# ACT issues the stores of the values' output in the K and V stage of a two-layer decoder trunk

## The chip, the cores and the metric

One Trainium2 chip, one program on all 8 cores. Each core has five engines with a queue of instructions each: TensorE (PE), VectorE (DVE), ScalarE (ACT), GpSimd (POOL) and SyncE (SP), and DMAs can be issued from the queues of ACT, POOL and SP. The time is the device time of the slowest core, in microseconds (us); the median of the runs is compared.

## The reference, cut to what matters

The trunk has two layers. Between them one shared set of keys and values is computed from the residual stream, used by the second layer's attention and returned as outputs:

```python
kv_shift, kv_scale = jnp.split(silu_c @ p['w_ada_kv'] + p['b_ada_kv'], 2, axis=-1)
k_rows, v_rows = jnp.split(modulate(x, kv_shift, kv_scale) @ p['w_kv'], 2, axis=-1)
k_rows = rope(k_rows.reshape(B, T, DIL_HEADS, DIL_HD), positions)
v_rows = v_rows.reshape(B, T, DIL_HEADS, DIL_HD)
```

x has 1024 features, w_kv is 1024 x 2048, there are 16 heads of 64. Ahead of it stand an FFN, a gated linear attention and an FFN (layer 0); behind it FFN, dilated attention and FFN (layer 1).

## The kernel before

Each core works on one prompt of 2048 tokens and on 16 sample tokens. All five engines have programs written by hand, stage after stage: FFN 0, linear attention, FFN 1, **the K and V stage**, FFN 2, queries, attention, FFN 3. A wait (`wait_ge`) stands in an engine's queue ahead of the instruction that needs it, and everything behind it on that engine waits too.

The K and V stage has 16 rounds (`for r in range(16)` in `pe_kv`, `act_kv`, `dve_kv`, `pool_kv`, `sp_kv`). A round is one unit of keys (256 features by 512 tokens) and two tiles of values (128 tokens by 512 features; three in the last two rounds, two of these of the 16 sample tokens). What goes on in a round:

- PE: `pe_kv_k` (L2285) makes the keys' unit in two PSUM banks with 16 matmuls, then `pe_kv_v` (L2309) makes each tile of values in PSUM bank 6 or 7 in turn with 8 matmuls. A tile waits until ACT has emptied the bank of the tile two before it (`a_vo`).
- DVE: `dve_kv_rope` (L2401) multiplies both banks of keys by cosine and by sine (tile k_s); also parts of FFN 1's last LayerNorm.
- POOL: `pool_kv_o` (L2181) adds or subtracts these products into k_out, two halves, four buffers; `pool_kv_kout` (L2229) issues the store of each half to the output k_fm (256 KB). Then for each tile of values: `pool_kv_vb` (L2192) casts k_vo to bf16 (k_vst, four buffers), and `pool_kv_vscr` (L2246) issues its store to the scratch vscr (192 KB).
- ACT: `act_kv_vo` (L2350) copies a tile of values from PSUM to k_vo, four buffers; a buffer is written again only once its store to the output four tiles ago has landed (`d_vout`) and POOL has cast it (`g_vb`). `act_kv_kb` (L2357) turns a half of the keys into bf16 (k_st, six buffers). Further LayerNorm and modulation work (L748, L755) stands between the rounds.
- SP: for each round `sp_kv_vout` (L2240) for both tiles of values, k_vo to the output v_tm (256 KB each), and `sp_kv_kscr` (L2235) for both halves of keys, k_st to the scratch kscr (128 KB each), in one queue.

Behind the stage FFN 2 writes over the stage's buffers: its first product f_g (L1170, DVE) waits until every store of `d_vscr` (L1156) and `d_vout` (L1158) has landed, and its weights' loads on POOL wait for `d_kout`.

Of the kernel before, what the change touches and what calls it, by code (L numbers as in the profile page):

```python
# [39 lines left out]
def mk(ap, dims):  # L40
    return bass.AP(ap.tensor, ap.offset, [list(d) for d in dims])


def split_last(ap, a, b):
    d = list(ap.ap)
    st, c = d[-1]
    assert c == a * b
    return mk(ap, d[:-1] + [(st * b, a), (st, b)])
# [120 lines left out]
KV_R = [(2 * r_, 2 * r_ + 1) for r_ in range(14)] + [(28, 29, 30), (31, 32, 33)]  # L169
# [51 lines left out]
def build_program():  # L221
# [48 lines left out]
    def ps(name, shape, dt):  # L270
        return es.enter_context(nc.psum_tensor(name, list(shape), dt))[:]

    def sem(name):
        return es.enter_context(nc.semaphore(name))
# [25 lines left out]
    psF = ps("psF", [128, 8, 512], F32)  # L300
# [100 lines left out]
    p_ont = sem("p_ont")  # L401
    v_sr = sem("v_sr")

    v_vst1 = sem("v_vst1")
    p_kp = sem("p_kp")
    a_ks = sem("a_ks")
    p_sw = sem("p_sw")
# [28 lines left out]
    p_co = sem("p_co")  # L436
    v_crd = sem("v_crd")
    v_co = sem("v_co")
    v_ci = sem("v_ci")


    pre_w = [at("pre_w%d" % i, 16384 + i * 4096, [128, KC, 256], BF16) for i in range(NPRE)]
# [297 lines left out]
    def act_ln_x(e, li, lo, n, c):  # L740
        i = xn_no(li, lo, c)
        tb = ln_bufs(li, lo, n)[3]
        e.wait_ge(v_t2, i + 1)
        xs, t = x[:, c, lo:lo + n], tb[i % 2][:, 0:n]
        if li == GLA_LI:

            xs, t = by_token(xs, n), tok_order(t, n)
        e.activation(out=xs, in_=t, func=AF.Identity, bias=lnp_sb[:, 1, li, c:c + 1],  # L748
                     scale=lnp_sb[:, 0, li, c:c + 1]).then_inc(a_xn, 1)


    def act_mod1(e, dst, lo, n, k, mod_t, sh_oc, sc_oc, li_before):
        if li_before is not None:
            e.wait_ge(a_xn, xn_no(li_before, lo, k) + 1)
        e.activation(out=dst[:, k, :], in_=x[:, k, lo:lo + n], func=AF.Identity, bias=mod_t[:, sh_oc + k, 0:1],  # L755
                     scale=mod_t[:, sc_oc + k, 0:1]).then_inc(a_mod, 1)
# [315 lines left out]
    def ln_left(li):  # L1072
        los = LOS[2:] if li in FFN_LI else LOS[3:]
        return [(li, lo, 512 if lo < T else 16, c) for lo in los for c in range(KC)]
# [1108 lines left out]
    def pool_kv_vb(e, vi):  # L2183
        lo, nt, hb = KV_V[vi]
        e.wait_ge(a_vo, vi + 1)
        if vi >= 4:
            e.wait_ge(d_vscr[vi % 4], 16 * (vi // 4))
        else:
            e.wait_ge(v_vst1, 4)
        vi_ = k_vo[vi % 4][0:nt]  # L2190
        vo = k_vst[vi % 4][0:nt]
        e.tensor_copy(out=mk(vo, [vo.ap[0], (192, 4), (128, 2), (1, 64)]), in_=mk(vi_, [vi_.ap[0], (128, 4), (64, 2), (1, 64)])).then_inc(g_vb, 1)  # L2192

    def sp_kv(e):
        e.wait_ge(p_ada, len(ADA))
        for i in range(2):
            e.dma_start(out=cs0[:, i, :], in_=ropet[i][:, 0:1024]).then_inc(d_rope, 16)
        e.wait_ge(p_y, RES[2, DN_END, KC - 1] + 1)
        e.wait_ge(d_rope, 32)
        for i in range(2):  # L2200
            e.dma_start(out=k_cs1[:, i, :], in_=ropet[i][:, 1024:NT]).then_inc(d_rope, 16)
        for r in range(16):
            v = KV_R[r]
            sp_kv_vout(e, v[0])
            if r == KUT:
                e.wait_ge(g_ko, 2 * KUT + 2)
                e.dma_start(out=k_fm[:, :, T:NT], in_=ks_f).then_inc(d_y, 16)
            sp_kv_vout(e, v[1])
            sp_kv_kscr(e, 2 * r)
            sp_kv_kscr(e, 2 * r + 1)  # L2210
            for vi in v[2:]:
                sp_kv_vout(e, vi)

    def vscr_rows(lo, nt, hb):

# [5 lines left out]
    def k_half(i):  # L2221

        u = KUN[i // 2]
        return KU[u] + (2 * u + i % 2,)
# [6 lines left out]
    def sp_kv_kscr(e, i):  # L2231
        m, lo, o = k_half(i)
        e.wait_ge(a_kb, i + 1)
        row = (m * 256 + i % 2 * 32) * T + lo
        e.dma_start(out=bass.AP(kscr.tensor, int(kscr.offset) + row, [[64 * T, 4], [T, 32], [1, 512]]), in_=k_st[i % 6]).then_inc(d_kscr[i // 2 % 3], 16)  # L2235

    def sp_kv_vout(e, vi):
        lo, nt, hb = KV_V[vi]
        e.wait_ge(a_vo, vi + 1)
        e.dma_start(out=v_tm[lo:lo + nt, hb * 512:hb * 512 + 512], in_=k_vo[vi % 4][0:nt]).then_inc(d_vout[vi % 4], 16)  # L2240
# [71 lines left out]
    def kv_left(r, left):  # L2312

        return [left.pop(0) for _ in range(2) if left]

    def act_kv(e):
        left = ln_left(2)
        mod_q = [(lo, k) for lo in LOS[:2] for k in range(KC)]
        e.wait_ge(a_rs, LNT[2, T] + 1)
        for r in range(16):  # L2320
            for q in kv_left(r, left):
                act_ln_x(e, *q)
                if q[1] == 1024:
                    act_mod1(e, k_h1[:, :, 0:512], 1024, 512, q[3], modkv, 0, 8, 2)
            for n, vi in enumerate(KV_R[r]):
                act_kv_vo(e, vi)
                if n < 2:
                    act_kv_kb(e, 2 * r + n)
            if r == KUT:
                e.wait_ge(g_ko, 2 * KUT + 2)  # L2330
                e.activation(out=ks_b, in_=ks_f, func=AF.Identity).then_inc(a_ks, 1)
            elif r == KUT + 1:
                e.wait_ge(p_sw, 1)
                for i2 in range(2):
                    ka = ks_all[:, i2, 0:1]
                    e.activation(out=mk(ka, [ka.ap[0], (32, 4), (1, 16)]), in_=split_last(psF[:, 3 - i2, 128:192], 4, 16), func=AF.Identity).then_inc(a_ks, 1)
            if r >= 8:
                e.wait_ge(p_kp, 8)
                e.wait_ge(p_vp, 16)
                for lo_, k_ in mod_q[:2]:  # L2340
                    act_mod1(e, f_h0[:, :, lo_:lo_ + 512], lo_, 512, k_, mods[:, 1], 0, 8, 2)
                mod_q = mod_q[2:]
# [9 lines left out]
    def act_kv_kb(e, i):  # L2352
        m, lo, o = k_half(i)
        e.wait_ge(g_ko, o + 1)
        if i >= 6:
            e.wait_ge(d_kscr[i // 2 % 3], 32 * (i // 6))
        e.activation(out=tok_order(k_st[i % 6], 512), in_=by_token(k_out[i % 4], 512), func=AF.Identity).then_inc(a_kb, 1)  # L2357

    def dve_kv(e):
        left = ln_left(2)  # L2360
        e.wait_ge(p_y, RES[2, DN_END, KC - 1] + 1)
        for v_ in k_vst:

            e.memset(v_[:, :, 64:128], 1.0).then_inc(v_vst1, 1)
        for q in kv_left(0, left):
            dve_ln_x(e, *q)
        for r in range(16):
            if r == 0:
                e.wait_ge(d_rope, 32)
            elif r == 8:  # L2370
                e.wait_ge(d_rope, 64)
            if r == KUT:
                dve_kv_rope(e, KUT)
            dve_kv_rope(e, KUN[r])
            for q in kv_left(r + 1, left):
                dve_ln_x(e, *q)
            if 4 <= r < 8:
                for k_ in (2 * r - 8, 2 * r - 7):
                    dve_mod1(e, k_h1[:, :, 512:1024], 1536, 512, k_, modkv, 0, 8, 2)
            elif r == 12:  # L2380
                e.wait_ge(a_xn, xn_no(2, T, KC - 1) + 1)
                dve_smod(e, k_h1[:, :, 1024:1040], modkv, 0, 8, "kv", tmp16)
# [479 lines left out]
    def dve_att(e):  # L2862
        e.wait_ge(v_qs, 16)
        e.wait_ge(v_qt2, NQP)
        e.memset(psF[:, 6, 168:192], 0.0).then_inc(v_ci, 1)
        e.wait_ge(d_wqkmsk, 32 + 16)
        for b in range(4):
            dve_att_m16(e, b, 0, b)
        for n in range(NSET + 5):
            if n < NSET:  # L2870
                dve_att_m(e, n)
            if n % 3 == 2 and NSET + 3 > n >= 5:
                dve_att_n(e, (n - 5) // 3)
            if n % 6 == 3 and n < NSET:
                dve_smp_k(e, n // 6)
            if n % 6 == 1 and n > 6:
                dve_smp_m(e, n // 6 - 1)
            if n % 6 == 4 and n > 6:
                dve_smp_o(e, n // 6 - 1)
# [50 lines left out]
    def pe_smp_s(e, u):  # L2930
        s, c = u // 8, u % 8
        if u == 0:
            e.wait_ge(v_qs, 16)
            e.wait_ge(v_ci, 1)
        e.wait_ge(v_ckt, u + 1)
        if u > 0:
            e.wait_ge(v_co, 2 * u)
        q = qbd[:, c, s, :]
        for tile in range(7):
            e.matmul(psF[:, 6, tile * 24:tile * 24 + 24], lhsT=c_kt[u % 2][:, tile * 128:(tile + 1) * 128], rhs=q, start=True, stop=True)  # L2940
        e.matmul(psF[0:16, 6, 168:192], lhsT=ks_all[:, c, :], rhs=q, start=True, stop=True).then_inc(p_cs, 1)
# [325 lines left out]
```

## Time and profile before

| | us |
|---|---|
| median of 3 runs (3199.55 to 3533.36) | 3200.49 |
| the profiled execution's own time | 3205.61 |
| its span on the slowest core (core 6) | 3204.0 |
| spans of the eight cores | 3181.6 to 3204.0 |
| PE busy in the span | 2870.3 (90%) |
| the K and V stage on core 6 (its first values' matmul to FFN 2's first matmul) | 1456.4 to 1603.6 |

Times of the trace are counted from the span's start, on core 6 where nothing else is said. "SPq" is SP's queue issuing a DMA, and the time beside it is that of the issue, not of the transfer; "to landing" runs from the issue to the arrival. A line such as "ACT k_vo L2350 <- DMA v_tm<-k_vo: 53.2, 15" means that ACT sat idle for 53.2 us in 15 places ahead of L2350, and that the last thing it waited for was that store.

### The profile page before, as it was taken

To read this page: it belongs to the slowest core of one execution; us is meant where nothing else is said; L and a number is where in the kernel's file an instruction comes from. 1 tells how busy PE (TensorE), PEld (TensorE's weight loads), DVE (VectorE), ACT (ScalarE), POOL (GpSimd) and SP (SyncE) were. 2 spreads that over 40 slices of the span, in tenths; PEclk is the share of its full clock that TensorE was granted. 3 is DMA by queue.
4 is the path that set the end of the run, shared out by engine and by line. 5 is a ranking of instruction groups with operands and counts; after the bars stand their busy time and mean duration, and the time that the engine had idled before them with its cause. 6 is when DMAs were issued, how large, how long until landed. Compare 5 with 4: busy or idle time off the path is not lost.

```text
span 3204.0 us, 55636 instructions; the slowest of 8 cores (3181.6 to 3204.0 us)
## 1 busy us (share of the span) xinstructions
PE 2870.3 (90%) x19329; PEld 1610.0 (50%) x19492; DVE 1394.5 (44%) x2548; ACT 1182.1 (37%) x1953; POOL 568.2 (18%) x784
## 2 busy tenths in 40 slices
PE   3999998899969999998789999988787877999997
PEld 1445665344434446663334466634466643444664
DVE  0124424566553234246311352476566757314426
ACT  1222322655553215216431152130187856322313
POOL 0011100011121111106610000056633310000000
PEclk9999999899979999999999999999898989999998
DMA  7777876355447877747644434453598930443661
GB/s 132 139 113 121 141 121 97 53 79 80 80 86 129 140 124 126 134 74 191 185 96 84 75 66 78 75 125 88 123 176 165 173 71 1 80 74 72 129 116 54
DMA packets 229822, 341.53 MB, mean 107 GB/s; under 512 B 87392, under 2 KB 166656, under 8 KB 229296
## 3 DMA queue, kind: packets, MB, share of 16 engines
q0 software_dynamic: 117648, 251.47, 48.0%
q1 hardware_dynamic: 111904, 86.50, 9.9%
q8 instruction: 165, 2.70, 0.3%
q14 instruction: 105, 0.86, 0.1%
HBM read 523.42 MB, written 51.10 MB: 179 GB/s over the span
## 4 chain that ended last, share of the span: by engine, by line
PE 69%; DMA 10%; issue 6%; DVE 5%; ACT 4%; SPq 4%; POOL 1%; DVEq 0%; ACTq 0%; POOLq 0%
PE psF L955 19%; PE psF L960 19%; PE psF L987 15%; PE psF L1009 2%; DMA qscr<-q_st 2%; PE psF L1582 2%; SPq L2240 1%; PE psF L1510 1%; DMA x<-xin 1%; DMA t_qz<-qscr 1%; DMA v_tm<-k_vo 1%; PE psF L1401 1%; PE psF L2514 1%; DMA f_wdn<-w_dn 1%; PE psF L3006 1%
## 5 line engine op out<-in xcount | busy, mean ns | idle before, releaser
L955 PE MATMUL psF<-f_h,f_wup 128*128 128x347 bf16 (+2 forms) x3481 | 692.2, 340 | 25.6 <-DVE f_acq L726 6.2
L960 PE MATMUL psF<-f_h,f_wup 128*128 128x512 bf16 (+2 forms) x3494 | 690.9, 340 | 8.3 <-DVE f_g L1170 7.0
L1170 DVE TENSOR_TENSOR f_g<-psF,f_sa 128x512 bf16<-128x512 f32 (+2 forms) x440 | 258.7, 588 | 898.6 <-PE psF L960 861.0
L987 PE MATMUL psF<-f_g,f_wdn 128*128 128x512 bf16 (+2 forms) x2962 | 539.1, 343 | 15.7 <-DVE f_g L1170 7.6
L1104 ACT ACTIVATE f_sa<-psF 128x512 f32<-128x512 f32 (+2 forms) x440 | 225.9, 514 | 833.5 <-PE psF L955 820.2
L955 PEld LDWEIGHTS psF<-f_h,f_wup 128*128 128x128 bf16 x3520 | 340.0, 98 | 295.6 <-issue 38.9
L960 PEld LDWEIGHTS psF<-f_h,f_wup 128*128 128x128 bf16 x3520 | 346.1, 98 | 283.0 <-issue 16.7
L987 PEld LDWEIGHTS psF<-f_g,f_wdn 128*128 128x128 bf16 x2992 | 290.6, 98 | 258.7 <-issue 18.9
L663 DVE SCALAR_TENSOR_TENSOR x<-psF,mods,x 128x512 f32<-128x512 f32 (+2 forms) x160 | 103.0, 644 | 384.3 <-PE psF L987 351.1
L870 POOL DMA_DIRECT2D f_wup<-w_up x176 | 94.0, 535 | 926.4 <-PE psF L960 841.7
L639 ACT ACTIVATE f_zq<-x 128x512 f32<-128x512 f32 (+2 forms) x140 | 76.6, 547 | 452.1 <-DVE x L663 378.7
L748 ACT ACTIVATE x<-f_t,lnp_sb 128x512 f32<-128x512 f32 (+3 forms) x160 | 115.5, 729 | 121.9 <-DVE f_t L738 121.6
L2836 ACT ACTIVATE t_P<-psF 128x1024 bf16<-128x1024 f32 (+2 forms) x128 | 121.4, 956 | 49.1 <-PE psF L2791 47.8
L2434 POOL TENSOR_TENSOR q_st<-q_s 128x512 bf16<-128x512 f32 x96 | 120.6, 1272 | 77.3 <-DVE q_s L2576 38.3
L905 POOL DMA_DIRECT2D f_wdn<-w_dn x58 | 30.8, 533 | 498.2 <-PE psF L987 351.1
L755 ACT ACTIVATE f_h<-x,mods 128x512 bf16<-128x512 f32 x120 | 94.3, 803 | 41.1 <-DMA x<-xin 41.1
L2514 PE MATMUL psF<-f_h,q_wp 128*128 128x512 bf16 x377 | 89.7, 396 | 13.7 <-DVE q_s L2576 13.2
L2815 PE MATMUL psF<-t_P,t_v 128*128 128x128 bf16 (+1 forms) x752 | 80.2, 246 | 24.2 <-DVE t_P L2904 23.6
L2904 DVE TENSOR_TENSOR t_P<-t_P,t_msk 128x1024 bf16<-128x1024 bf16 (+2 forms) x128 | 81.7, 645 | 44.1 <-ACT t_P L2836 42.7
L2514 PE MATMUL psF<-q_h,q_wp 128*128 128x512 bf16 x376 | 88.1, 395 | 10.3 <-DVE q_s L2576 9.6
L2791 PE MATMUL psF<-t_qz,t_kt 128*128 128x128 bf16 (+1 forms) x752 | 82.5, 250 | 12.2 <-DMA t_qz<-qscr 6.8
L808 POOL DMA_DIRECT2D ada_w<-w_ada x64 | 34.0, 532 | 318.8 <-PE psF L825 318.8
(304 smaller groups left out, 3457.0 us busy)
## 6 DMA issues: line engine op xcount, KB each, us to landing
f_wup<-w_up POOLq DMA_DIRECT2D x176, 512.0 KB, 7.1
f_wdn<-w_dn POOLq DMA_DIRECT2D x64, 704.0 KB, 8.8
ada_w<-w_ada POOLq DMA_DIRECT2D x64, 512.0 KB, 8.1
qscr<-q_st SPq DMA_DIRECT2D x96, 128.0 KB
t_v<-vscr SPq DMA_DIRECT2D x16, 768.0 KB, 7.9
x<-xin SPq DMA_DIRECT2D x4, 2048.0 KB, 26.5
g_w<-w_in_v POOLq DMA_DIRECT2D x8, 1024.0 KB, 9.9
g_w<-w_in_r POOLq DMA_DIRECT2D x8, 1024.0 KB, 9.5
```

Of the source, the lines that this page charges most:

```text
L663: last = e.scalar_tensor_tensor(out=xs, in0=Y[:, 0:m], scalar=mod_t[:, g_oc + c, 0:1], in1=xs, op0=ALU.mult, op1=ALU.add)
L748: e.activation(out=xs, in_=t, func=AF.Identity, bias=lnp_sb[:, 1, li, c:c + 1], scale=lnp_sb[:, 0, li, c:c + 1]).then_inc(a_xn, 1)
L755: e.activation(out=dst[:, k, :], in_=x[:, k, lo:lo + n], func=AF.Identity, bias=mod_t[:, sh_oc + k, 0:1], scale=mod_t[:, sc_oc + k, 0:1]). ...
L870: e.dma_start(out=f_wup[i % 3], in_=w_up[f, j]).then_inc(d_wup[i % 3], 16)
L955: m = e.matmul(pa, lhsT=wt[:, 0, k, :], rhs=f_h[:, k, lo - h0:lo - h0 + n], start=(k == 0), stop=(k == KC - 1))
L960: m = e.matmul(pu, lhsT=wt[:, 1, k, :], rhs=f_h[:, k, lo - h0:lo - h0 + n], start=(k == 0), stop=(k == KC - 1))
L987: m = e.matmul(Y, lhsT=f_wdn[w % 2][:, kk, :], rhs=f_g[:, kk, lo - h0:lo - h0 + n], start=(kk == 0), stop=(kk == NJ - 1))
L1104: e.activation(out=f_sa[u % 2][:, 0:n], in_=bank(u % 2, n), func=AF.Silu).then_inc(a_silu, 1)
L1170: e.tensor_tensor(out=f_g[:, j, lo - h0:lo - h0 + n], in0=bank(2 + u % 2, n), in1=f_sa[u % 2][:, 0:n], op=ALU.mult).then_inc(v_g, 1)
L2434: e.tensor_tensor(out=q_out(i), in0=q_s[i % 3][:, 0, :], in1=q_s[i % 3][:, 1, :], op=(ALU.subtract, ALU.add)[s]).then_inc(g_qo, 1)
L2514: mm = e.matmul(psF[:, b + s, :], lhsT=q_wp[m][:, s, k, g * 128:(g + 1) * 128], rhs=hb[:, k, lo - h0:lo - h0 + 512], start=(k == 0), stop= ...
L2836: e.activation(out=t_P[2 * (st % 2) + j][:, lo:hi], in_=slot(sn, lo, hi), func=AF.Exp, scale=0.125).then_inc(a_p, 1)
```

## The change

The stores of the values to v_tm leave SP's queue and stand in ACT's, each behind the copy that fills its buffer and behind the conversion of a half of keys that follows (the third tile of the last two rounds has no such conversion). SP keeps the kscr stores and one small store of keys; POOL keeps all of its DMAs. Two semaphores are merged into one (v_vst1 and v_ci into v_init), with the waits' numbers changed to fit. No transfer is added, dropped or resized.

```diff
     def sp_kv(e):
...
         for r in range(16):
-            v = KV_R[r]
-            sp_kv_vout(e, v[0])
             if r == KUT:
                 e.wait_ge(g_ko, 2 * KUT + 2)
                 e.dma_start(out=k_fm[:, :, T:NT], in_=ks_f).then_inc(d_y, 16)
-            sp_kv_vout(e, v[1])
             sp_kv_kscr(e, 2 * r)
             sp_kv_kscr(e, 2 * r + 1)
-            for vi in v[2:]:
-                sp_kv_vout(e, vi)
...
-    def sp_kv_vout(e, vi):
+    def act_kv_vout(e, vi):
         lo, nt, hb = KV_V[vi]
         e.wait_ge(a_vo, vi + 1)
         e.dma_start(out=v_tm[lo:lo + nt, hb * 512:hb * 512 + 512], in_=k_vo[vi % 4][0:nt]).then_inc(d_vout[vi % 4], 16)
...
                 act_kv_vo(e, vi)
                 if n < 2:
                     act_kv_kb(e, 2 * r + n)
+                act_kv_vout(e, vi)
```

ACT's queue in round 6, before. The names with their buffers: k_vo0 and k_vo1 are the two tiles of values, k_st0 and k_st1 the bf16 halves of keys, and the semaphores waited for stand in brackets.

```order
L2350 ACTIVATE k_vo0<-psF 128x512 [waits p_vp,d_vout0,g_vb]
L2357 ACTIVATE k_st0<-k_out0 128x512 [waits g_ko,d_kscr0]
L2350 ACTIVATE k_vo1<-psF 128x512 [waits p_vp,d_vout1,g_vb]
L2357 ACTIVATE k_st1<-k_out1 128x512 [waits g_ko,d_kscr0]
L748 ACTIVATE x<-f_t0,lnp_sb 128x512 [waits v_t2]
```

The same place of ACT's queue in the changed kernel, whose line numbers are 1 to 6 lower:

```order
L2345 ACTIVATE k_vo0<-psF 128x512 [waits p_vp,d_vout0,g_vb]
L2352 ACTIVATE k_st0<-k_out0 128x512 [waits g_ko,d_kscr0]
L2234 DMA v_tm<-k_vo0 128x512 [waits a_vo]
L2345 ACTIVATE k_vo1<-psF 128x512 [waits p_vp,d_vout1,g_vb]
L2352 ACTIVATE k_st1<-k_out1 128x512 [waits g_ko,d_kscr0]
L2234 DMA v_tm<-k_vo1 128x512 [waits a_vo]
```

Two DMAs per round have come in, each behind one conversion; the second tile's copy now stands behind the first tile's DMA.

SP's queue at the start of the stage, before, and then in the changed kernel:

```order
L2240 DMA v_tm<-k_vo0 128x512 [waits a_vo]
L2240 DMA v_tm<-k_vo1 128x512 [waits a_vo]
L2235 DMA kscr<-k_st0 4x32x512 [waits a_kb]
L2235 DMA kscr<-k_st1 4x32x512 [waits a_kb]
L2240 DMA v_tm<-k_vo2 128x512 [waits a_vo]
L2240 DMA v_tm<-k_vo3 128x512 [waits a_vo]
```

```order
L2229 DMA kscr<-k_st0 4x32x512 [waits a_kb]
L2229 DMA kscr<-k_st1 4x32x512 [waits a_kb]
L2229 DMA kscr<-k_st2 4x32x512 [waits a_kb]
L2229 DMA kscr<-k_st3 4x32x512 [waits a_kb]
```

SP has lost its two stores of values in each round; the kscr stores follow each other.

## Rows read from the trace of the kernel before

**Rows 1.** The waits of 1450 to 1610 us: total us, times, longest.
```profile
ACT k_vo L2350 <- DMA v_tm<-k_vo: 53.2, 15, 8.7
DVE k_s L2401 <- PE psF L2285: 46.0, 10, 15.2
...
PE psF L2309 <- ACT k_vo L2350: 22.9, 8, 4.8
POOL k_vst L2192 <- ACT k_vo L2350: 22.2, 9, 4.4
```

**Rows 2.** SP's queue in time, 1440 to 1640: start, us, what.
```profile
1482.60 6.85 SPq L2240 DMA_DIRECT2D v_tm<-k_vo  x2
1489.55 5.28 SPq L2235 DMA_DIRECT2D kscr<-k_st  x2
...
1576.30 3.30 SPq L2240 DMA_DIRECT2D v_tm<-k_vo  x2
1579.69 2.44 SPq L2235 DMA_DIRECT2D kscr<-k_st  x2
```

**Rows 3.** SP's stores L2240, durations of the issue in 1482 to 1582, and landing.
```profile
L2240 SPq DMA_DIRECT2D v_tm<-k_vo x20: 337/2566/8986, 1482.6 to 1579.0; - x20
...
DMA to landing us min/median/max: 9.7/14.1/20.3
```

**Rows 4.** The same stores in 1460 to 1474, the stage's first four.
```profile
L2240 SPq DMA_DIRECT2D v_tm<-k_vo x4: 332/342/344, 1460.7 to 1470.4; - x4
...
DMA to landing us min/median/max: 6.0/8.2/10.5
```

**Rows 5.** A window: us, PE, PEld, DVE, ACT, POOL busy, PEclk, DMA share, GB/s.
```profile
1497.72:1598.75 101.03, 77.54 (x380) 33.19 (x384) 44.64 (x52) 46.77 (x70) 65.73 (x86) 0.92 0.66 185
```

**Rows 6.** POOL in time: round 4 whole, the next rounds' starts.
```profile
1490.19 2.53 POOL L2181 TENSOR_TENSOR k_out<-k_s 128x512 f32<-128x512 f32 x2
1492.67 1.20 POOL L2229 DMA_DIRECT2D k_fm<-k_out  x2
1493.87 0.62 POOL L2192 CAST k_vst<-k_vo 128x512 bf16<-128x512 f32 x1
1495.06 0.73 POOL L2246 DMA_DIRECT2D vscr<-k_vst  x1 [0.57 <-POOL k_vst L2192]
...
1497.72 2.51 POOL L2181 TENSOR_TENSOR k_out<-k_s 128x512 f32<-128x512 f32 x2
...
1554.57 0.60 POOL L870 DMA_DIRECT2D f_wup<-w_up  x1
...
1598.75 2.54 POOL L2181 TENSOR_TENSOR k_out<-k_s 128x512 f32<-128x512 f32 x2 [2.70 <-DVE k_s L2401]
```

**Rows 7.** ACT in time, round 12.
```profile
1570.41 0.60 ACT L2350 ACTIVATE k_vo<-psF 128x512 f32<-128x512 f32 x1 [8.69 <-DMA v_tm<-k_vo]
1570.90 1.07 ACT L2357 ACTIVATE k_st<-k_out 128x512 bf16<-128x512 f32 x1
1571.88 0.58 ACT L2350 ACTIVATE k_vo<-psF 128x512 f32<-128x512 f32 x1
```

**Rows 8.** Landings of POOL's stores, L2229 and then L2246, whole stage.
```profile
DMA to landing us min/median/max: 5.6/8.4/14.2
```
```profile
DMA to landing us min/median/max: 5.0/9.9/13.0
```

**Rows 9.** Core 1, a window with the columns of rows 5.
```profile
1455.00:1480.00 25.00, 25.00 (x117) 11.20 (x115) 19.67 (x22) 18.69 (x25) 20.56 (x27) 1.00 0.79 228
```

**Rows 10.** PE in time: the keys of rounds 3 and 4.
```profile
1482.94 3.62 PE L2285 MATMUL psF<-f_h,k_wk 128*128 128x512 bf16 x16
...
1489.84 3.62 PE L2285 MATMUL psF<-f_h,k_wk 128*128 128x512 bf16 x16
```

**Rows 11.** The stage's end in time: chain of waits, then DVE and PE, then POOL.
```profile
1604.87 13.28 DMA v_tm<-k_vo
```
```profile
1618.52 1.29 DVE L1170 TENSOR_TENSOR f_g<-psF,f_sa 128x512 bf16<-128x512 f32 x2 [18.91 <-DMA v_tm<-k_vo]
```
```profile
1619.35 3.57 PE L960 MATMUL psF<-f_h,f_wup 128*128 128x512 bf16 x8 [6.98 <-DVE f_g L1170]
```
```profile
1607.39 0.69 POOL L2246 DMA_DIRECT2D vscr<-k_vst  x1 [0.54 <-POOL k_vst L2192]
```
```profile
DMA to landing us min/median/max: 10.4/10.4/10.4
```

More of the change, by code:

```diff
@@ L402, in build_program @@
     v_sr = sem("v_sr")
-    v_vst1 = sem("v_vst1")
+    v_init = sem("v_init")
     p_kp = sem("p_kp")
@@ L438, in build_program @@
     v_co = sem("v_co")
-    v_ci = sem("v_ci")
     pre_w = [at("pre_w%d" % i, 16384 + i * 4096, [128, KC, 256], BF16) for i in range(NPRE)]
@@ L2188, in pool_kv_vb @@
         else:
-            e.wait_ge(v_vst1, 4)
+            e.wait_ge(v_init, 4)
         vi_ = k_vo[vi % 4][0:nt]
@@ L2362, in dve_kv @@
         for v_ in k_vst:
-            e.memset(v_[:, :, 64:128], 1.0).then_inc(v_vst1, 1)
+            e.memset(v_[:, :, 64:128], 1.0).then_inc(v_init, 1)
         for q in kv_left(0, left):
@@ L2864, in dve_att @@
         e.wait_ge(v_qt2, NQP)
-        e.memset(psF[:, 6, 168:192], 0.0).then_inc(v_ci, 1)
+        e.memset(psF[:, 6, 168:192], 0.0).then_inc(v_init, 1)
         e.wait_ge(d_wqkmsk, 32 + 16)
@@ L2933, in pe_smp_s @@
             e.wait_ge(v_qs, 16)
-            e.wait_ge(v_ci, 1)
+            e.wait_ge(v_init, 5)
         e.wait_ge(v_ckt, u + 1)
```

## The prediction

> **What bounds the kernel now.** The page comes first: PE is busy for nine tenths of the span, so a change away from PE can only win where PE stands still for it. The second look is at the K and V stage by its waits [rows 1]: ACT sits idle for 53.2 us in 15 places ahead of its copy of the values, and what ended this each time was a store of values that landed. It passes on: PE waits 22.9 us for ACT to empty a bank, and POOL waits 22.2 us for the values. DVE's 46.0 us ahead of the keys are the same delay seen from an engine that isn't short of time.
>
> The third look asks why the stores land late, and SP's queue in time tells [rows 2]. From 1482.60 to the end of the last row, 1582.13, ten rounds stand there, one row of two stores of values and one of two kscr stores each. The ten rows of values add up to 64.6 us and the ten of kscr to 33.2, together 97.8 of 99.5 us: SP issues without a pause, and issuing is what takes long. A store of values takes 2.57 us to issue in the median and up to 8.99, and lands 14.1 us after its issue [rows 3]. The same instruction took 0.34 us and landed after 8.2 us for the first four stores of the stage, when nothing was piled up [rows 4]. So SP's path holds a few transfers, pushes back when these are in flight, and lets about 9.8 us pass for a round's four (97.8 / 10).
>
> Yet the DMA engines aren't full: in the 101.0 us from round 5 to round 15 their share is 0.66, at 185 GB/s [rows 5]. The limit is therefore the one queue and not, as far as this shows, the 16 engines behind it.
>
> **What each engine would need.** POOL: a round is 2.53 for the two halves of keys, 1.20 for issuing them, and for each tile of values 0.62 (cast), 0.57 (wait for itself) and about 0.72 (issue): 7.55, and round 4 did take 1497.72 - 1490.19 = 7.53 [rows 6]. PE: 1489.84 - 1482.94 = 6.9 [rows 10]. ACT: 46.77 us busy in ten rounds, 4.7 each [rows 5]. The ten rounds took 101.0, so 10.1 each. POOL is next in line once the stores are no longer late.
>
> **The change part by part.** *Removed from SP:* 34 issues. Nobody else waits behind them but the kscr stores, and these have six buffers that no row of the waits names. It is worth nothing by itself; SP's own time costs nothing.
>
> *Added to ACT:* 34 issues, each with a wait for ACT's own copy. The conversion of keys (1.07 us, its successor starting 0.98 later [rows 7]) is queued ahead of the issue, so the copy (0.60) is finished while the conversion runs, and an issue of 0.34 us has about 0.5 us of cover. At the price of rows 4 all but the two stores without a conversion are hidden; these show about 0.6 + 0.34 each, 2 us in all, beside POOL's work, so zero on the path. No row shows ACT issuing a DMA. The bounds are SP's: 0.34 (nothing piled up) and 3.23, the mean in the ten rounds (64.6 / 20). What is behind it on ACT is the next copy, and PE and POOL wait for that. I take a value near the low end, since ACT's queue would carry two transfers a round and not four: under 1 us. At 3.23 with nothing hidden ACT's round would be 4.7 + 6.5 = 11.2; with 1 us of cover each, 9.2.
>
> *The waits for `d_vout`:* a buffer comes round after two rounds. At POOL's pace that is 15.1 us, less about 1.5 for the copy and the issue, so landings up to 13.6 us cost nothing. The 14.1 of rows 3 would not do, the 8.2 of rows 4 does, and that one was measured with POOL and weights active too. Likewise POOL's own stores: k_out has to land within about 15.1 - 2.5 = 12.6 us, and lands in 8.4 (14.2 at most); vscr in 9.9 (13.0 at most) [rows 8]. They have a few us to spare, and denser traffic will use some of it.
>
> *The traffic:* the same bytes in less time. Rounds of 8.3 us instead of 10.1 want 185 x 10.1 / 8.3 = 225 GB/s and a share of 0.66 x 10.1 / 8.3 = 0.80. Core 1 had 228 GB/s at a share of 0.79 with PE never idle [rows 9], so that is within what a core does, with little left.
>
> *The sum for rounds 5 to 14:* POOL's floor is 10 x 7.55 = 75.5, plus two loads of FFN weights (0.60 each) and the sample keys (0.60), 1.8 in all [rows 6], plus about 1.7 for the third tile in round 14: 79.0. Against 101.0 that is 22 us at most. I take back 5 us, half a us a round, for landings that grow with the traffic, which leaves 17. Rounds 0 to 4 ran at POOL's pace already: zero.
>
> *The end of the stage:* FFN 2's first f_g waits for the last landing, 1604.87 + 13.28 = 1618.15, and PE stands for 6.98 us [rows 11]. With the values' store gone ahead, what is late next is POOL's last vscr store: issued at 1607.39, landed 10.4 us later at 1617.8. That leaves 0.4 us of gain, taken as zero; were it to land sooner too, as much as 7.0.
>
> *The merged semaphore* is passed long before anyone needs it: zero.
>
> Sum: -17 us. From the profiled execution's own 3205.6 this gives 3188.6. The median of the runs is 5.1 us under the profiled execution; from it the same sum gives 3200.5 - 17 = 3183.5. I predict 3184. A measurement of this kernel tells from no change about 2%, or 64 us; even the whole stall isn't that large.
>
> **Rivals.**
>
> *No gain, the limit is shared.* If the path behind both queues and not SP's own is what takes 9.8 us for a round's four stores, ACT's issues and SP's share this rate, the landings stay near 14 us, and the rounds at 10: about 3200. For it: nothing in the trace shows a second queue beside SP's draining faster. Against it: the share of 0.66 while SP is held back [rows 5]. [...]
>
> *POOL's stores pay for it.* Two queues beside POOL's take more turns at the DMA engines, and k_out lands later. If its landing grows from 8.4 to 16 us, a round can't be shorter than (16 + 2.5) / 2 = 9.25, and ten rounds win 8: 3192. It turns into a loss only past 17.7 us of landing (2 x 10.1 - 2.5). For it: 14.2 was seen. Against: 8.4 in the median.
>
> *Slower: ACT is stuck in issuing.* If the push-back stays and now holds ACT, the copies and conversions come late, where before they ran beside it. The point is an issue of (10.1 - 4.7) / 2 = 2.7 us with no cover, 3.7 with 1 us. With SP's 3.23 ACT needs 9.2 to 11.2 a round. If ACT's issue has to wait out the kscr stores' push-back too, it is 4.7 + 9.8 = 14.5, 44 us more in ten rounds. The middle, 11.8, gives 17 more: 3217. For it: single issues of 9 us; PE has two banks only, so PE stops soon. Against: half of the transfers per queue.
>
> **How the numbers follow.** Forecast 0.52, no gain 0.22, POOL's stores 0.13, slower 0.13. The forecast alone spans 3171 (22 and all of the 7.0 at the end) to 3192. The range has to take in no gain and a small loss: 3168 to 3209; outside it I leave most of the last rival and the rest of the first. By more than 2%: faster 0.01, slower 0.02; the remaining 0.97 lies within.
>
> **What would show it.** Right: ACT's wait for v_tm falls from 53 us to under 10; its issues have a median under 1 us and a landing under 11; kscr issues fall to about 0.5 to 0.7; POOL's rounds take 7.6 to 8.5 from round 5 on; GB/s rises to some 220. Wrong: ACT issues of 2 us or more with the landing still near 14 (the shared limit, or the loss), POOL waiting for its own k_fm or vscr, or a stage as long as before although ACT no longer waits. On the other cores the same stage stands with the same wait, so the slowest core should shift with core 6; if the end grows by what the rounds win, the sum is wrong there.

## The result, and the profile after

| | before | changed |
|---|---|---|
| median of 11 runs, us | 3203.74 | 3190.13 |
| ratio to before, 95% interval | | 0.9971 (0.9957 to 0.9984) |
| spans of the eight cores in the profiled execution, us | 3181.6 to 3204.0 | 3171.8 to 3184.5 |

Some executions, of both kernels and of most variants below, were disturbed and much longer; the ratios and the times quoted for e9 leave them out, which is why the two medians differ by more than the ratio says. At a time of about 3200 us the ratio is a gain of 9.3 us (5 to 14). The forecast was 16.5. The direction was right, the size was not.

The waits of the changed kernel in 1440 to 1610 us, on its slowest core (core 4), as in [rows 1]:

```profile
ACT k_st L2352 <- DMA kscr<-k_st: 49.1, 9, 8.8
DVE k_s L2396 <- PE psF L2279: 39.9, 9, 12.8
PEld psF L2303 <- issue: 37.4, 39, 6.8
DVE f_g L1169 <- DMA vscr<-k_vst: 22.6, 1, 22.6
PE psF L2303 <- ACT k_vo L2345: 20.2, 8, 6.3
```

ACT no longer waits for v_tm at all. It now waits 49.1 us for kscr, ahead of its conversion of the keys, where it waited 53.2 for v_tm [rows 1], and PE still waits 20.2 us for ACT. The wait has changed its name and kept its size.

The two kinds of stores, each by its source line, durations of the issue in ns and the landing. First the values on ACT, then kscr on SP:

```profile
L2234 ACTq DMA_DIRECT2D v_tm<-k_vo x34: 321/338/1824, 1452.1 to 1590.6; - x34
...
DMA to landing us min/median/max: 4.9/8.8/12.4
```

```profile
L2229 SPq DMA_DIRECT2D kscr<-k_st x32: 503/2378/9712, 1453.1 to 1590.2; - x32
...
  ACT k_st L2352: 49.1, 9
```

The values behave as hoped: 0.34 us to issue and 8.8 to land, where [rows 3] had 2.57 and 14.1. ([rows 3] are the ten rounds from 1482; in about the same stretch the changed kernel has 0.34 and 9.2.) But SP, which now has two stores of 128 KB a round and hardly anything else, takes 2.4 us in the median and up to 9.7 for each. SP's queue in time is nearly as full as in [rows 2]:

```profile
1469.59 101.19 SPq L2229 DMA_DIRECT2D kscr<-k_st  x21
1570.88 6.23 SPq L2204 DMA_DIRECT2D k_fm<-ks_f  x1
1577.20 13.46 SPq L2229 DMA_DIRECT2D kscr<-k_st  x6
```

A row of this view runs from its first issue to the end of its last, with what lies between. The 21 issues by themselves add up to 83.5 us of the 101.19. One store every 4.8 us makes 9.6 a round, with half of the transfers and a third of the bytes that took 9.8 before. The chain that ended last, over the stage (start, us, what), names their landings:

```profile
1491.88 22.35 DMA kscr<-k_st
1518.26 23.19 DMA kscr<-k_st
...
1557.72 22.96 DMA kscr<-k_st
1594.74 9.64 DMA vscr<-k_vst
```

And a window with the columns of [rows 5]:

```profile
1490.00:1590.00 100.00, 78.50 (x393) 33.44 (x391) 43.07 (x50) 49.13 (x74) 68.19 (x90) 0.93 0.69 186
```

PE is about as busy as before (78.5 us in 100, where it was 77.5 in 101), and 186 GB/s is the old 185.

**Where the 9 us came from.** Two stretches are taken on every core and averaged over the eight: from the first to the last matmul of values (by the first and last start on PE's line of these matmuls), and from there to FFN 2's first product f_g on DVE.

| mean of 8 cores, us | first to last values' matmul | then to f_g |
|---|---|---|
| before | 144.3 | 20.8 |
| changed | 142.0 | 16.8 |

So the rounds gave 2.3 us and the end of the stage 4.0, in one execution of each kernel. Their sum, 6.3, lies within the 5 to 14 of the ratio.

### The profile page after: what moved, and what is told of

Read it like the earlier page. It is cut to its first block, busy times and chain, and to the rows that moved or that the text cites. A ratio compares the mean times of both kernels' runs of the same rounds, so it can differ in the third digit from the quotient of the medians.

```text
span 3184.5 us, 55799 instructions; the slowest of 8 cores (3171.8 to 3184.5 us)
## 1 busy us (share of the span) xinstructions
PE 2880.5 (90%) x19492; PEld 1608.3 (51%) x19492; DVE 1393.7 (44%) x2548; ACT 1182.4 (37%) x1953; POOL 568.0 (18%) x784
## 3 DMA queue, kind: packets, MB, share of 16 engines
q1 hardware_dynamic: 107232, 78.04, 9.1%
## 4 chain that ended last, share of the span: by engine, by line
PE 71%; DMA 9%; issue 5%; DVE 5%; ACT 4%; SPq 3%; POOL 1%; DVEq 0%; ACTq 0%; POOLq 0%
PE psF L954 19%; PE psF L959 19%; PE psF L986 16%; PE psF L1008 2%; DMA qscr<-q_st 2%; DMA kscr<-k_st 2%; PE psF L1581 2%; DMA t_qz<-qscr 1%; PE psF L1509 1%; DMA x<-xin 1%; PE psF L1400 1%; PE psF L2509 1%; SPq L2229 1%; PE psF L2786 1%; POOL q_st L2429 1%
## 5 line engine op out<-in xcount | busy, mean ns | idle before, releaser
L954 PE MATMUL psF<-f_h,f_wup 128*128 128x512 bf16 (+2 forms) x3520 | 699.3, 341 | 21.3 <-DVE f_acq L725 6.2
L959 PE MATMUL psF<-f_h,f_wup 128*128 128x512 bf16 (+2 forms) x3520 | 693.7, 340 | 4.5 <-DVE f_g L1169 4.5
L747 ACT ACTIVATE x<-f_t,lnp_sb 128x512 f32<-128x512 f32 (+3 forms) x160 | 115.5, 729 | 123.0 <-DVE f_t L737 119.9
```

Source lines behind the costliest of these rows:

```text
L954: m = e.matmul(pa, lhsT=wt[:, 0, k, :], rhs=f_h[:, k, lo - h0:lo - h0 + n], start=(k == 0), stop=(k == KC - 1))
L959: m = e.matmul(pu, lhsT=wt[:, 1, k, :], rhs=f_h[:, k, lo - h0:lo - h0 + n], start=(k == 0), stop=(k == KC - 1))
```

## The experiments

Each run is named by its label, and its ratio is to the kernel before on the same chip. Theory "form": the kscr stores are slow because of how their destination is written, as 4 groups of 32 rows. From e5 on it is called "number of groups": the fewer groups a store has, the slower it is. Rival "queue": SP's path is slow as such. In e1, e2 and e5 to e7 the queries keep their old row order while the keys get a new one, so attention pairs the wrong features and its output is not the reference's; no instruction and no byte is left out. The other runs compute all of the reference.

**e1, e2: kscr as 128 rows at one step.** Partition p of half s goes to row 2p+s. In e1 SP issues only kscr, in e2 it issues all four stores, as before the change.

```diff
-        row = (m * 256 + i % 2 * 32) * T + lo
+        row = (m * 256 + i % 2) * T + lo
-        ... [[64 * T, 4], [T, 32], [1, 512]] ...
+        ... [[2 * T, 128], [1, 512]] ...
```

> The changed kernel, but each half of the keys goes to rows 2p+s of kscr (p the partition, s the half), so that the store's destination is 128 rows at one step (128x512) and not 4 groups of 32 rows (4x32x512). Bytes, row length (1 KB), issue count and queue as in the changed kernel. The queries keep their old row order, so the attention pairs keys and queries otherwise; no work is left out. [...] Rival 'queue': any queue of SP drains slowly beside POOL's and ACT's; issues stay at 2 us or more and the ratio at 0.997.

> The kernel before, with the same change of kscr's rows alone: SP keeps all four stores of a round. Queries keep their old row order. Theory 'form': SP's four issues take about 0.35 us each, 1.4 a round, the values land after 8 to 10 us and not 14, ACT's wait of 53 us falls under 8, and the gain is nearly that of the first run: ratio 0.991 to 0.995, so that the move to ACT was not what the stage needed. Rival 'queue': one queue for four stores a round is the limit whatever their form; SP's issues stay at 2 us and more, ratio 0.998 to 1.002.

Measured: e1 0.9895 (0.9869 to 0.9922), e2 0.9883 (0.9854 to 0.9911). Both gain more than the change did, and slightly more than theory "form" had for them (0.991 to 0.994 and 0.991 to 0.995), and e2 does so without the change. By the two stretches of the table above e1 has 123.0 and 15.9 us, e2 122.1 and 16.7. The stores' lines of e1, kscr and then the values:

```profile
L2229 SPq DMA_DIRECT2D kscr<-k_st x32: 319/320/411, 1452.4 to 1575.3; - x32
```

```profile
L2234 ACTq DMA_DIRECT2D v_tm<-k_vo x34: 322/338/1083, 1451.3 to 1575.8; - x34
...
DMA to landing us min/median/max: 2.8/4.8/10.2
```

and of e2 the values, with all four stores of a round on SP:

```profile
L2240 SPq DMA_DIRECT2D v_tm<-k_vo x34: 331/338/1364, 1459.9 to 1581.8; - x34
...
DMA to landing us min/median/max: 2.6/6.0/9.9
```

The same bytes go through the same single queue, and the issue of values takes 0.34 us where it took 2.57, the landing 6.0 where it took 14.1 [rows 3]. The rival "queue" falls: SP's queue wasn't the limit; what was in it was. The waits of e1 show what bounds now:

```profile
ACT k_st L2352 <- POOL k_out L2180: 46.0, 15, 4.6
```

ACT waits for POOL's half of the keys. POOL's pace is what the prediction named as next in line; it is reached here, and was not by the change.

**e3: the old addresses, in four DMAs.**

```diff
-        e.dma_start(out=... [[64 * T, 4], [T, 32], [1, 512]] ..., in_=k_st[i % 6]).then_inc(...)
+        for a in range(4):
+            e.dma_start(out=... row + a * 64 * T, [[T, 32], [1, 512]] ..., in_=k_st[i % 6][32 * a:32 * a + 32]).then_inc(...)
```

> The changed kernel, with each kscr store issued as four DMAs of 32 rows, to the very addresses it wrote before. 128 issues where there were 32. [...] Rival 'addresses': rows of 1 KB at steps of 4 KB are slow to write wherever they are issued; SP stays blocked, ratio 0.997. Rival 'count': SP pays per DMA and loses: ratio over 1.0.

Measured: 0.9910 (0.9877 to 0.9944), the rounds 123.8, and ACT waits for kscr 8.7 us in 2 places. Theory "form" had 0.991 to 0.996 and a wait under 10 us. The issues took longer than the 0.35 us it had for them:

```profile
L2230 SPq DMA_DIRECT2D kscr<-k_st x128: 302/875/2829, 1447.7 to 1575.6; - x128
```

Every byte goes where it went before, so "addresses" falls. The four issues of a store do take SP more time than the one had, 3.7 us together (0.92 each in the mean) against 3.0. But they land after 4.8 us in the median, where the chain above has landings of 22 to 23, and nobody waits long for them. So "count", which foresaw a loss, falls as well.

**e4: the two kinds of stores exchanged.** ACT issues kscr, each behind its conversion; SP the values.

```diff
-            sp_kv_kscr(e, 2 * r)
-            sp_kv_kscr(e, 2 * r + 1)
+            for vi in KV_R[r]:
+                act_kv_vout(e, vi)
...
-                act_kv_vout(e, vi)
+                    sp_kv_kscr(e, 2 * r + n)
```

> The changed kernel with the two kinds of stores exchanged: ACT issues kscr, each behind its own conversion (so ACT also waits about 1 us for it), SP issues the stores of values. Theory 'form': slowness goes with kscr and not with the queue: SP's issues of values take 0.34 us and land in 9 us, ACT's issues of kscr take 2 us or more and hold up the next copy: ACT's round is 4.7 + 2 x 2.4 + 2 x 0.9 = 11.3 against 10.1 before, so the kernel is 0 to 15 us slower than before: ratio 1.000 to 1.005. Rival 'queue': ACT's issues stay near 0.5 us and SP's values take 2 us: ratio 0.997 to 1.000.

Measured: 0.9966 (0.9929 to 1.0003), the rounds 144.0 and the end 14.2. The slowness goes with kscr: SP's values now take 0.33 us in the median and 0.50 at most. ACT's kscr issues, one stretch in time:

```profile
1532.64 0.57 ACT L2345 ACTIVATE k_vo<-psF 128x512 f32<-128x512 f32 x1
1533.12 1.08 ACT L2352 ACTIVATE k_st<-k_out 128x512 bf16<-128x512 f32 x1
1534.28 4.96 ACTq L2229 DMA_DIRECT2D kscr<-k_st  x1
1539.45 0.60 ACT L2345 ACTIVATE k_vo<-psF 128x512 f32<-128x512 f32 x1 [5.24 <-issue]
```

This is what the prediction's third rival feared: an issue of 4.96 us stands in ACT's queue and the next copy starts 5.24 us late. It was rarer than expected, though (0.61 us in the median, 7.6 at most), so the 11.3 us a round of the expectation were wrong: the rounds took 144.0 in all, where the kernel before has 144.3. Whoever waits in front of the slow store, the round keeps its length.

**e5, e6, e7: 16, 8 and 2 groups.** In place of 4 groups of 32 rows: 16 of 8, 8 of 16, 2 of 64. All have two levels like the original.

```diff
-        row = (m * 256 + i % 2 * 32) * T + lo
+        row = (m * 256 + i % 2 * 8) * T + lo
-        ... [[64 * T, 4], [T, 32], [1, 512]] ...
+        ... [[16 * T, 16], [T, 8], [1, 512]] ...
```

(e5; e6 has 16 for 8, [[32 * T, 8], [T, 16]]; e7 has 64, [[128 * T, 2], [T, 64]].)

> The changed kernel with kscr's rows regrouped so that the store has 16 groups of 8 rows (16x8x512): still two levels, as 4x32 has, and the same bytes, row length and issues. Queries keep their order; no work is left out. [...] Rival 'two levels': any two-level destination is slow; issues stay at 2 us and more and the ratio at 0.997.

> The same with 8 groups of 16 rows. [...] Rival 'two levels': 0.997.

> The same with 2 groups of 64 rows. [...] Rival 'two levels': two levels cost the same whatever the number of groups, ratio 0.997.

| groups x rows | first to last values' matmul, mean of 8 cores, us | kscr issue, median us | packets of SP's queue (q1) | ratio to before |
|---|---|---|---|---|
| 2 x 64 (e7) | 166.5 | 4.94 | 107168 | 1.0057 (1.0011 to 1.0102) |
| 4 x 32 (the changed kernel) | 142.0 | 2.38 | 107232 | 0.9971 (0.9957 to 0.9984) |
| 8 x 16 (e6) | 123.3 | 0.58 | 107360 | 0.9873 (0.9809 to 0.9937) |
| 16 x 8 (e5) | 122.8 | 0.52 | 107616 | 0.9886 (0.9832 to 0.9939) |
| one step of 128 (e1) | 123.0 | 0.32 | 107616 | 0.9895 (0.9869 to 0.9922) |

The packets are those of the whole execution, from the profile's list of DMA queues. From e7, its kscr line and its longest wait (in 1430 to 1640 us):

```profile
L2229 SPq DMA_DIRECT2D kscr<-k_st x32: 536/4944/14046, 1478.6 to 1661.8; - x32
```

```profile
ACT k_st L2352 <- DMA kscr<-k_st: 82.3, 12, 13.7
```

"Two levels" falls (16 x 8 is as fast as one step), and the time grows as the groups get fewer from 8 on: 123.3, 142.0 and 166.5 us for 8, 4 and 2. Theory "number of groups" had a ratio of 0.988 to 0.992 for e5, with issues near 0.5 us and about 123 us from the first to the last values' matmul, 0.988 to 0.993 for e6 and 1.02 to 1.03 for e7. The order came out, and so did the place of the break, between 8 and 4 groups; the size of e7 did not: 24.5 us more than 4 x 32, where 90 were expected. The 90 were the author's estimate, from a price per row and an assumption on how a store's rows are shared out over the DMA engines. No run shows that sharing, so why fewer groups are slower stays open.

What the profile does show is a count of packets that goes with the groups. With 32 stores of 128 rows each, the counts differ from that of 4 x 32 by -2, +4, +12 and +12 packets a store. The absolute number stands in e4, where ACT's queue carries nothing but the 32 kscr stores:

```profile
q10 hardware_dynamic: 4224, 4.19, 0.4%
```

4224 packets are 132 a store, 128 rows and 4 more. So the packets beyond the rows are 2, 4, 8, 16 and 16 in the order of the table: as many as the groups, and 16 for the one step of 128 rows.

**e8, e11 and e10: the keys and the queries.** The queries' store to qscr had the same 4 groups of 32. With both at rows 2p+s, keys and queries agree again, and all of the reference is computed. e8 and e11 are the same kernel, with the values' stores on ACT; e10 has them on SP.

```diff
-        o = ... + i % 2 * 32) * 1536 + g * 512
+        o = ... + i % 2) * 1536 + g * 512
-        return bass.AP(qscr.tensor, o, [[64 * 1536, 4], [1536, 32], [1, 512]])
+        return bass.AP(qscr.tensor, o, [[2 * 1536, 128], [1, 512]])
```

> The changed kernel with kscr's rows at 2p+s and qscr's rows likewise, so that keys and queries agree and all of the reference is computed. qscr's store also had 4 groups of 32 rows. Theory 'number of groups': what the first run won on kscr, and in the queries' stage POOL's wait for qscr's landing (37.1 us in 14 places before) goes as well, of which PE sees a part: 5 to 15 us more, ratio 0.984 to 0.988. Rival: that wait is covered by PE's or DVE's own pace there; ratio as in the first run, 0.989.

> The kernel before (values' stores on SP) with kscr's and qscr's rows at 2p+s, the whole reference computed. [...] Rival: SP's four issues a round still cost something and this one is 5 us or more behind the next.

> The changed kernel with kscr's and qscr's rows at 2p+s, again, beside the run before this one on the same chip: ratio 0.981 to 0.987.

Measured: e8 0.9830 (0.9755 to 0.9905); e10 0.9862 (0.9845 to 0.9880), median 3154.94 us; e11 0.9858 (0.9841 to 0.9876), median 3156.38. e10 and e11 ran on one chip and can't be told apart (their medians are 1.4 us apart, where the author expected at most 3): once kscr and qscr are well formed, it is worth nothing that can be measured here who issues the values. Both beat the kernel before and the changed one. In the queries' stage POOL's wait for qscr went from 36.7 us in 13 places (changed kernel) to this in e8:

```profile
L2478 SPq DMA_DIRECT2D qscr<-q_st x96: 319/320/1778, 2054.9 to 2247.6; - x96
...
  POOL q_st L2429: 20.9, 3
```

The ratios of e1 and e11 (0.9895 and 0.9858) can't show what this is worth, since the two ran on different chips and their intervals overlap. The stage itself does. From the first to the last matmul of the queries, as a mean of the 8 cores, it takes 208.1 us before, 204.7 in the changed kernel and 203.9 in e1, but 188.7, 190.2 and 188.2 in e8, e10 and e11.

**e9: only the last round's values on ACT.** From the kernel before; rounds 0 to 14 stay on SP.

```diff
+            if r < 15:
+                sp_kv_vout(e, v[0])
...
+                if r == 15:
+                    sp_kv_vout(e, vi)
```

(the first part in SP's program, for all three stores; the second in ACT's)

> The kernel before, with only the three stores of values of round 15 on ACT; those of rounds 0 to 14 stay on SP. Theory 'two gains': the changed kernel won 4.0 us at the end of the stage (last values' matmul to FFN 2's first product, mean of the cores 20.8 before, 16.8 after), because the last store no longer stands behind kscr in SP's queue, and 2.3 us in the rounds (144.3 to 142.0). This kernel then has rounds of 144 and an end of 17, and wins 4 us: ratio 0.998 to 1.000, the end being what shows it. Rival: the end grows shorter only because the whole queue is shorter by then; the end stays at 20.

No ratio came of it. Two executions took 3193.58 and 3195.64 us, beside 3196.27 to 3204.52 for five of the kernel before. Its profiled execution has the end at 16.1 us (mean of 8 cores) against 20.8, and rounds of 147.2 against 144.3. The wait of f_g on its slowest core is now put down to POOL's store:

```profile
1601.87 1.29 DVE L1170 TENSOR_TENSOR f_g<-psF,f_sa 128x512 bf16<-128x512 f32 x2 [17.75 <-DMA vscr<-k_vst]
```

So the last round's move is enough for the gain at the end. It isn't the only way to it: e2 has 16.7 there with every store on SP, so what made the last store of values late was kscr's form ahead of it in the queue. The rounds' 2.9 us more in one execution are as large as the 2.3 us that the change was credited with there, so whether the change wins anything in the rounds stays open.

## Why the prediction was right or wrong

- *ACT waits for landings of v_tm; these are late because SP's queue is blocked:* right as far as it went. With kscr written in one step (e2) the stall is gone though all four stores stay in SP's queue. The 97.8 of 99.5 us hold short gaps inside the rows; the 40 issues by themselves are 95.5 us, which changes nothing in the reading.
- *The limit is SP's queue and not what lies behind it:* **the step that failed.** It rested on a share of 0.66 for the DMA engines [rows 5], which is a mean over 16; that they had room in the mean did not make the queue the limit. What held SP was the form of one kind of its stores: with four stores a round in the same queue, the rounds took 144.3 us with kscr as 4 groups and 122.1 as one step (e2). Moving the others away left SP at 9.6 us a round where it had 9.8. The rival "no gain, the limit is shared" came nearer: the rounds took 142.0 us for 144.3. Its mechanism missed too: ACT's issues did not share the slow rate (0.34 us in the median), and the landings of values did not stay near 14 us but fell to 8.8. And the limit was not the 16 engines as a whole, for e1 moved 232 GB/s at a share of 0.77.
- *Nobody waits behind kscr but six buffers that no row names; freeing SP is worth nothing by itself:* wrong. No row named them because v_tm's landing stood in front of them. The six buffers cover three rounds, the four of values two, so with v_tm out of the way kscr's landings of 22 to 23 us were next. This was the question "what is late next", answered with POOL only.
- *The price of an issue on ACT, 0.34 us and covered by the conversion:* right, 0.338 in the median, and of ACT's waits in the stage only 2.9 us in 3 places, ahead of L747, come from its own issuing. In e4 the bound at the other end was seen as well.
- *Ten rounds at 8.4 us win 17:* not there; the rounds won 2.3. Yet POOL's floor was well placed: with kscr well formed the stage is 21 us shorter (144.3 to 123.0 in e1), beside the 22 at most.
- *The traffic of 225 GB/s is within reach:* right, but only in the experiments. A window of e1 on its slowest core:

```profile
1480.00:1560.00 80.00, 73.11 (x388) 32.08 (x386) 47.88 (x60) 46.57 (x69) 65.50 (x85) 1.00 0.77 232
```

  TensorE's granted clock is 1.00 in this window, where the windows with stalls have 0.92 [rows 5] and 0.93. What part of the experiments' gain comes with the clock was not separated.

- *The half a us a round taken back for longer landings:* in the changed kernel POOL's stores did land later, 9.5 us for k_out and 10.7 for vscr where [rows 8] have 8.4 and 9.9, and nobody waited for them in the rounds. At POOL's own pace the sign was wrong: in e1 they land after 5.3 and 6.0 us, and the values after 4.8.
- *The end of the stage, zero:* mis-sized, it won 4.0. It was worked out on core 6 alone, where v_tm and vscr landed 0.4 us apart [rows 11] and the end was 16.6 us. The mean of the cores was 20.8, and on cores 0, 1, 3, 4 and 5 it was 20.8 to 25.6. On core 6 itself nothing was won (18.2 after). The forecast had the term's upper bound, 7.0, from core 6's PE.
- *The merged semaphore, zero:* nothing in the trace speaks against it; it wasn't tried alone.

## What to carry to other kernels

When a queue issues without a pause, look at each kind of transfer in it: an issue that takes long may be paying for its neighbour, as the values' 2.57 us did, which were 0.34 with kscr in one step (e2). A mean share of 0.66 for the DMA engines did not show here that the queue was the limit, so try another form of the destination first: another order of the rows won 1.1%, where moving 34 DMAs to another engine won 0.3%. And when a wait is removed, price every other wait that the same round would meet next, the ones that no row names too, and take the end of a stage from all cores.

## What the runs showed of the hardware that was not expected

- A store of 128 rows of 1 KB takes 0.32 us to issue as one step of 128 rows with the queue to itself (e1), 0.76 in the median behind stores of values (e2), 0.50 at least as 4 groups of 32, and 4.9 in the median, in a stage with steady traffic, as 2 groups of 64. From 8 groups up the stage is no longer than with one step (123.3 and 122.8 us beside 123.0).
- Such a store has 132 packets as 4 groups (4224 for 32 stores, e4). By the differences of SP's queue it has 130 as 2 groups (e7), 136 as 8 (e6), and 144 both as 16 (e5) and as one step (e1).
- The kscr stores as 4 groups slowed the others on their queue: the values' stores took 2.57 us to issue on SP beside them [rows 3], 0.34 on SP beside kscr in one step (e2), and 0.34 on ACT in the changed kernel, there at the same traffic (185 and 186 GB/s). What held up SP's queue in the changed kernel didn't hold up ACT's: the longest issue took 9.7 us on SP and 1.8 on ACT.
